# Top-k threshold search: counts on packed 16-bit digits by VectorE alone, and a mask for equal keys through an int8 code

**Profiler page.** The page is one execution under the profiler, slowest core; times in us unless marked ns, Lnnn a source line. Parts: engine busy times, 40 slices in busy tenths (PEclk is TensorE's granted clock), DMA queues, the critical chain, the costliest instruction groups (busy, mean ns, idle before and its releaser), DMA issues. The chain is left out here.

```text
span 6965.6 us, 109293 instructions
## 1 busy us (share of the span) xinstructions
PE 6170.4 (89%) x36862; PEld 3839.1 (55%) x36862; DVE 4272.6 (61%) x9687; ACT 4092.7 (59%) x6364; POOL 1750.0 (25%) x4379
## 2 busy tenths in 40 slices
PE   6999999799999999999999989798999699999960
PEld 2888888234444444444444455574555467767740
DVE  1555555698988888989999986544666510011027
ACT  0555555799998899999999987322333122222125
POOL 0111111253311223333333322001111133333335
PEclk8999999999999999999999999979999799999985
DMA  6111111000000000000000000333333388888888
GB/s 220 43 43 48 45 47 33 10 8 6 8 8 6 6 6 6 7 7 9 9 9 8 8 7 7 129 122 94 100 105 100 135 327 333 328 324 336 326 307 311
DMA packets 282078, 695.46 MB, mean 100 GB/s; under 512 B 105301, under 2 KB 151381, under 8 KB 241652
## 3 DMA queue, kind: packets, MB, share of 16 engines
q0 software_dynamic: 68256, 424.70, 16.5%
q1 hardware_dynamic: 210176, 251.94, 11.1%
q10 hardware_dynamic: 3190, 13.05, 0.5%
HBM read 552.03 MB, written 137.70 MB: 99 GB/s over the span
## 5 line engine op out<-in xcount | busy, mean ns | idle before, releaser
L1110 DVE TENSOR_SCALAR_CACHE_REDUCE at_junk<-at_key,at_thr 128x1376 int8<-128x1376 f32 (+50 forms) x990 | 1484.0, 1507 | 56.4 <-POOL at_thr L872 29.4
L906 ACT ACTIVATE at_junk<-at_key,at_thr 128x1056 int8<-128x1056 f32 (+48 forms) x990 | 1106.6, 1120 | 70.6 <-POOL at_thr L872 51.7
L1169 DVE CUSTOM_DVE_ANT_0 at_sm<-at_pS,at_drop 128x512 f32<-128x512 f32 (+3 forms) x1136 | 715.2, 646 | 119.8 <-PE at_pS L996 117.9
L996 PE MATMUL at_pS<-keep_KT,at_q 64*128 64x512 f32 (+3 forms) x2304 | 616.0, 611 | 85.2 <-DVE at_mx L1169 81.6
L1027 PEld LDWEIGHTS at_pT<-keep_ident,at_sm 128*128 128x128 f32 x4224 | 463.0, 142 | 397.4 <-issue 363.9
L955 ACT ACTIVATE at_pt_sb<-at_pT 128x1024 f32<-128x1024 f32 (+2 forms) x576 | 547.2, 950 | 161.0 <-PE at_pT L1027 158.4
L1027 PE MATMUL at_pT<-keep_ident,at_sm 128*128 128x128 f32 x4224 | 592.3, 282 | 6.7 <-ACT at_sm L948 3.6
L1038 PE MATMUL at_pO<-at_pt_sb,keep_V 128*64 128x128 f32 x8448 | 594.8, 282 | 0.7 <-DVE at_oT L1182 0.7
L862 POOL TENSOR_SCALAR at_kk<-at_cnt_act 128x1 f32<-128x1 f32 x960 | 231.3, 241 | 1412.8 <-ACT at_junk L906 1314.1
L2197 DVE TENSOR_TENSOR ex_gu<-ex_pg,ex_sg 128x256 f32<-128x256 f32 x96 | 40.8, 425 | 878.8 <-ACT ex_sg L2179 878.8
L1007 PE MATMUL at_pD<-keep_IKT,at_iq 32*128 32x512 f32 (+3 forms) x2060 | 558.9, 619 | 8.8 <-ACT at_relu L930 8.1
(11 more groups left out here) (447 smaller groups left out, 10468.1 us busy)
## 6 DMA issues: line engine op xcount, KB each, us to landing
scratch_ys<-ex_y SPq DMA_DIRECT2D x96, 512.0 KB, 2.6
scratch_x<-mx_x SPq DMA_DIRECT2D x33, 512.0 KB, 6.5
scratch_h<-mx_h SPq DMA_DIRECT2D x33, 512.0 KB, 2.6
cb_x<-scratch_x SPq DMA_DIRECT2D x33, 512.0 KB, 5.5
pj_x<-in_x_prompt SPq DMA_DIRECT2D x32, 512.0 KB, 3.4
mx_x<-in_x_prompt SPq DMA_DIRECT2D x32, 512.0 KB, 5.8
out_y_prompt<-cb_out SPq DMA_DIRECT2D x32, 512.0 KB, 4.6
scratch_qT<-pj_qT SPq DMA_DIRECT2D x33, 384.0 KB, 2.5
```

Of the source, the lines that this page charges most:

```text
L906: e.activation(junk[:, used(t, at.start, at.stop)], src[:, at], ACT.Sign, bias=bias, scale=-1.0, accum_out=cA[:, x:x + 1]).then_inc(sem("c ...
L996: last = e.matmul(pS[:, kv, 0:w], Q[rows, t % 4, p, :], KT[rows, c * CUT:c * CUT + w], start=True, stop=True)
L1110: e.tensor_scalar(junk[:, used(t, 0, N)], src[:, 0:N], value, None, ALU.is_ge, ALU.add, accum_out=cD[:, x:x + 1]).then_inc(sem("found", t), 1)
L1169: e.tensor_tensor_reduce(sm[:, kv, at:at + w], pS[:, kv, 0:w], gone, -HD ** -0.5, -NEG, ALU.add, ALU.min, mx[:, pair(t, p) % 2, kv, c:c + ...
```

**Old kernel.**

- time, median of 3 runs: 6961.29 us (6954.81 to 6975.01)
- span of the profiled execution: 6965.6 us
- TensorE busy: 6170.4 us, 89%
- VectorE busy: 4272.6 us, 61%
- ScalarE busy: 4092.7 us, 59%
- GpSimd busy: 1750.0 us, 25%

**Computes.**

```python
def block(args):                                   # 128 queries
    scores = indexer_scores(iqb, iwb, ik)          # sum_h w[h] * relu(q_idx[h] . k_idx[s])
    scores = jnp.where((key_pos[None, :] <= qpos[:, None])[None], scores, -jnp.inf)
    _, idx = lax.top_k(scores, n_sel)              # n_sel = 256
    valid = idx <= qpos[None, :, None]
    return selected_attention(qb, gather_rows(k, idx), gather_rows(v, idx), valid)
```

**Patch.** The search's passes 0 to 31 are taken by VectorE alone, on a packed int16 copy of the digit that is searched: a new piece `pack` copies the high halves out, and `build` writes the low digits after the first 16 passes. A pass is now two instructions: a compare that writes 0x4300 or 0x4301 as int16 for each key, and a sum that reads pairs of these as one float32, adds two such floats and accumulates; one logit read is put between the two. GpSimd takes the two counts in a float apart again (five operations for three). Only the last pass is still shared with ScalarE. The mask is made through an int8 code (`under`), and worked in place in `drop`. The model of loads, and with it splits and fillers, is adapted. Cut to its core:

```diff
-        PIECES = [("pass", i) for i in range(16)] + [("spread", 0), ("build", 0)] + [("pass", i) for i in range(16, 33)]
+        PIECES = [("pack", 0)] + [("pass", i) for i in range(16)] + [("spread", 0), ("build", 0)] + [("pass", i) for i in range(16, 33)]
...
+        rate = lambda i: VECTOR if i == 32 else 0.51 * VECTOR
...
-            counts = sum(L(t) for t, i in shared) * VECTOR * SCALAR / (VECTOR + SCALAR)
-            fills.append(int(max(0.0, FILL * max((v + a) / 2 + counts, 1.6 * len(shared)) - pe) / ARRAY))
+            counts = sum(L(t) * rate(i) / 2 for t, i in passes)
+            fills.append(int(max(0.0, FILL * max((v + a) / 2 + counts, 1.6 * len(passes)) - pe) / ARRAY))
...
+                n_act = max(64 * round(N / 64 * min(max(share, 0.0625), 0.875)), 64) if i == 32 else 0
...
# GpSimd: decide(t, i)
-                    ch.link(e.tensor_scalar(dlt[:, x], cD[:, x], TOPK - 0.25 if alone(t) else kk[:, x], step, ALU.is_ge, ALU.mult))
-                    moved = e.tensor_scalar(thr[:, x], dlt[:, x], thr[:, x], -max(step / 2, 1.0), ALU.add, ALU.add)
+                    e.wait_ge(sem("thr", t), event(t, i + 1 if i < 16 else i + 2))
+                    ch.link(e.tensor_scalar(thrm[:, x], thr[:, x], -max(step / 2, 1.0), None, ALU.add))
+                    e.wait_ge(sem("found", t), found(t, i) + 1)
+                    ch.link(e.tensor_scalar(whole[:, x], cD[:, x], 256.0, ROUND, ALU.min, ALU.add))
+                    ch.link(e.tensor_scalar(whole[:, x], whole[:, x], -ROUND, -65535.0 / 65536, ALU.add, ALU.mult))
+                    ch.link(e.tensor_scalar(dlt[:, x], cD[:, x], whole[:, x], (TOPK - 0.25) / 65536, ALU.add, ALU.is_ge))
+                    moved = e.tensor_scalar(thr[:, x], dlt[:, x], step, thrm[:, x], ALU.mult, ALU.add)
...
# ScalarE: the mask's code
-                    e.activation(drop[:, half(t), used(t, 0, N)], key[:, half(t), used(t, 0, N)], ACT.Relu, bias=big[:, x], scale=-BIG).then_inc(s["under"], 1)
+                    e.activation(code[:, used(t, 0, N)], key[:, half(t), used(t, 0, N)], ACT.Relu, bias=over[:, x], scale=-1.0).then_inc(s["under"], 1)
...
# VectorE: a pass
-                def count(t, i, src, value, n):
-                    e.wait_ge(sem("thr", t), event(t, n))
-                    ch.ready()
-                    wait(e, sem("found", t), found(t, i))
-                    N, x = splits[t, i], side(t)
-                    e.tensor_scalar(junk[:, used(t, 0, N)], src[:, 0:N], value, None, ALU.is_ge, ALU.add, accum_out=cD[:, x:x + 1]).then_inc(sem("found", t), 1)
+                def compare(t, i):
+                    N, x = splits[t, i], slice(side(t), side(t) + 1)
+                    e.wait_ge(sem("thr", t), event(t, i + 1 if i < 16 else i + 2))
+                    ch.ready()
+                    ch.then(e.tensor_scalar(hit[:, used(t, 0, N)], digit[:, used(t, 0, N)], thr[:, x], float(HIT), ALU.is_ge, ALU.add))
+                def add_up(t, i):
+                    N, x = splits[t, i], slice(side(t), side(t) + 1)
+                    pairs = hit[:, used(t, 0, N)].bitcast(F32)
+                    ch.ready()
+                    wait(e, sem("found", t), found(t, i))
+                    e.scalar_tensor_tensor(pairs[:, 0:N // 4], pairs[:, 0:N // 4], -2.0 * HITS, pairs[:, N // 4:N // 2], ALU.add, ALU.add, accum_out=cD[:, x]).then_inc(sem("found", t), 1)
...
+                    if what == "pack":
...
+                        e.tensor_copy(digits, high).then_inc(sem("thr", t), 1)
...
# build
-                        e.scalar_tensor_tensor(keys, mark[:, used(t, 0, N)], 131072.0, low, ALU.min, ALU.add).then_inc(sem("thr", t), 1)
+                        ch.link(e.scalar_tensor_tensor(keys, hit[:, used(t, 0, N)].bitcast(BF16), 131072.0, low, ALU.min, ALU.add))
+                        e.tensor_scalar(digits, keys, 65536.0, -OFFSET, ALU.max, ALU.add).then_inc(sem("thr", t), 1)
...
# the mask's last two steps
-                        ch.then(e.scalar_tensor_tensor(mark[:, part], runs[:, part], need[:, me], mark[:, part], ALU.is_lt, ALU.mult))
-                    elif what == "join":
+                        ch.then(e.scalar_tensor_tensor(kept[:, part], kept[:, part], need[:, me], code[:, part], ALU.is_ge, ALU.is_lt))
+                    elif what == "scale":
                         ch.ready()
-                        e.tensor_tensor(kept[:, every], mark[:, every], kept[:, every], ALU.subtract).then_inc(s["kept"], 1)
+                        e.tensor_scalar(kept[:, every], kept[:, every], BIG, None, ALU.mult).then_inc(s["kept"], 1)
...
# VectorE, each beat
                     for t, what, i in pieces:
-                        find(t, what, i)
-                        for one in left[:per]:
-                            read_logits(*one)
-                        del left[:per]
+                        now = left[:per]
+                        del left[:per]
+                        if what != "pass":
+                            find(t, what, i)
+                        elif i == 32:
+                            above(t)
+                        else:
+                            compare(t, i)
+                            for one in now[:1]:
+                                read_logits(*one)
+                            del now[:1]
+                            add_up(t, i)
+                        for one in now:
+                            read_logits(*one)
```

More of the change, by code:

```diff
@@ L662, in phase_attend @@
         r = sb("at_relu", [P, 3, 2, CUT])
-        key = sb("at_key", [P, 2, SEQ]); junk = sb("at_junk", [P, SEQ], mybir.dt.int8); mark = sb("at_mark", [P, SEQ], BF16); runs = sb("at_runs", [P, SEQ], BF16); drop = sb("at_drop", [P, 2, SEQ], BF16)
+        key = sb("at_key", [P, 2, SEQ]); digit = sb("at_digit", [P, SEQ], mybir.dt.int16); hit = sb("at_hit", [P, SEQ], mybir.dt.int16); code = sb("at_code", [P, SEQ], mybir.dt.int8); drop = sb("at_drop", [P, 2, SEQ], BF16)
         flips = sb("at_flips", [P, CUT], I32); causal = sb("at_causal", [P, P]); early = sb("at_early", [P, 3 * P], BF16)
@@ L667, in phase_attend @@
         oT = sb("at_oT", [P, P]); out = sb("at_out", [P, NKV, G, HD])
-        thr = sb("at_thr", [P, 2]); cD = sb("at_cnt_dve", [P, 2]); cA = sb("at_cnt_act", [P, 2]); kk = sb("at_kk", [P, 2]); dlt = sb("at_delta", [P, 2])
-        nb = sb("at_nb", [P, 2]); thr1 = sb("at_thr1", [P, 2]); big = sb("at_big", [P, 2]); eqv = sb("at_eqv", [P, 2]); need = sb("at_need", [P, 2])
+        thr = sb("at_thr", [P, 2]); thrm = sb("at_thr_low", [P, 2]); cD = sb("at_cnt_dve", [P, 2]); cA = sb("at_cnt_act", [P, 2]); kk = sb("at_kk", [P, 2]); whole = sb("at_whole", [P, 2]); dlt = sb("at_delta", [P, 2])
+        nb = sb("at_nb", [P, 2]); thr1 = sb("at_thr1", [P, 2]); over = sb("at_over", [P, 2]); eqv = sb("at_eqv", [P, 2]); need = sb("at_need", [P, 2])
         pD = pb("at_pD", [P, 2, CUT]); pS = pb("at_pS", [P, NKV, CUT]); pT = pb("at_pT", [P, NKV, CUT]); pW = pb("at_pW", [P, CUT]); pO = pb("at_pO", [P, CUT])
@@ L676, in phase_attend @@
         FILL = 0.7
+        HIT, ROUND = 0x4300, 1.5 * 2.0 ** 23
+        HITS = 128.0 + HIT / 65536.0
+        OFFSET = 98304.0
         STEPS = [[0], [1], *([30 - x, x] for x in (14, 13, 12, 11)), [31], [30], [29], [28], *([30 - x, x] for x in (3, 4, 5, 6, 7, 8, 9, 10)), [15], [2]]
@@ L687, in phase_attend @@
         width = lambda t, c: min(CUT, L(t) - c * CUT)
-        alone = lambda t: len(STEPS[STEP[t]]) > 2
         half = lambda t: STEP[t] % 2
@@ L701, in phase_attend @@
         event = lambda t, i: 35 * len(before(t)) + i
-        counted = lambda t, i: sum(1 if alone(x) else 34 for x in before(t)) + ((i >= 17) if alone(t) else i)
+        counted = lambda t, i: 2 * len(before(t)) + (i >= 17) + (i >= 34)
         found = lambda t, i: 33 * len(before(t)) + i
@@ L705, in phase_attend @@
         used = lambda t, a, b: slice(first(t) + a, first(t) + b)
-        PIECES = [("pass", i) for i in range(16)] + [("spread", 0), ("build", 0)] + [("pass", i) for i in range(16, 33)]
+        PIECES = [("pack", 0)] + [("pass", i) for i in range(16)] + [("spread", 0), ("build", 0)] + [("pass", i) for i in range(16, 33)]
         VECTOR, SCALAR = 1.042e-3, 0.834e-3
-        LOAD = {"spread": (0, 1), "build": (1, 0), "equal": (0.5, 0), "under": (0, 1), "scan": (2, 0), "excess": (1, 0), "join": (0.5, 0)}
+        LOAD = {"pack": (0.5, 0), "spread": (0, 1), "build": (1.5, 0), "equal": (0.5, 0), "under": (0, 1), "scan": (2, 0), "excess": (1, 0), "scale": (0.25, 0)}
+        rate = lambda i: VECTOR if i == 32 else 0.51 * VECTOR
         parts = lambda t, n: [(a, min(a + n, L(t))) for a in range(0, L(t), n)]
@@ L745, in phase_attend @@
                     due(base + 4, "mask", (t, what, 0))
-            pieces = [(t, *x) for t in group_of(k - 2) for x in [("scan", x) for x in parts(t, 1024)] + [("excess", x) for x in parts(t, 2048)] + [("join", 0)]]
```

(89 more changed lines are left out.)

**Effect.** Change in run time: +6.6%.

The changed kernel takes 7432.06 us (median of four runs) against 6968.15 us: a ratio of 1.0659 (95% interval 1.0633 to 1.0685), slower by 464 us. The last query rows of the attention stage leave PSUM at 4894 us instead of 4427, so all of it is lost in that stage.

What follows compares the result with a forecast made beforehand. The prediction took VectorE as the limit in the attention stretch: 125 us of added work less 175 us of idle time gave -50 us. It forecast 6910 us, 8 in 10 between 6780 and 7080.

Steps and rivals of the forecast that it cites:

- 125 us of added VectorE work: Attention stretch: 960 passes at 1.6 us against 1.5 (+90 us), plus packing, less smaller savings, add about 125 us.
- 175 us of VectorE's idle time that was to go: Attention stretch: with ScalarE free and fewer fillers in TensorE's queue, VectorE's idle 294 us shrinks by about 175 us.
- The step that failed: GpSimd's threshold chain: grows from three operations to five per pass, update alone 390 ns, but is mostly covered.
- the lengths of VectorE's new instructions: VectorE's search passes: compare 0.80 us and sum 0.80 us over the mean 2240 keys; packing twice, 41 us each.
- The rival named in the prediction: VectorE's 16-bit compare at only half rate: 0.58 us more in each of 960 passes, about 7400 us; slower 0.31.

**Why the prediction was wrong.**

The prediction was 50 us faster, from 125 us of added VectorE work and 175 us of VectorE's idle time that was to go. Measured: 464 us slower (1.0659, interval 1.0633 to 1.0685), outside its range of 6780 to 7080 us.

**The main cause: VectorE waits for GpSimd's threshold chain.** VectorE's idle time that the threshold ends rose from 29 to 455 us, and with the chain cut from five operations to two, and nothing else undone, the kernel took 7023 us instead of 7432. (That kernel decides by half of the count, so it shows where the time goes and is not one to use.) VectorE's own busy time in the stage grew by 35 us only. Over the kernels that were run, time above the kernel before goes with that wait:

| kernel | wait for the threshold, us | time above before, us |
|---|---|---|
| before | 29 | 0 |
| changed, two operations in the chain | 48 | 63 |
| changed, two operations, filler lengths of before | 48 | 112 |
| before, five operations per pass | 105 | 102 |
| changed, four operations (no second one) | 227 | 222 |
| changed, four operations (no low threshold) | 310 | 292 |
| changed, with the filler lengths of before | 452 | 450 |
| changed | 455 | 464 |

The column holds VectorE's wait alone. With five operations in the old kernel ScalarE, which counts there too, waited for the threshold as well, 159 us instead of 52. The row of the short chain with the old filler lengths shows that not all of the time goes with this wait.

**The step that failed** is the sentence that the other tile's pass and the logit reads "mostly cover" the chain of five. It gave the chain no term in the sum, and the one length that it named, 390 ns for the update, was taken beside the old count. The old count left GpSimd alone: two operations added to the old kernel took 227 and 213 ns and cost 102 us of time. Both instructions of the new pass hold GpSimd off while they run (an operation of 0.30 us took 0.96 beside the sum, one of 0.21 us took 1.11 beside the compare), so five operations take 2204 ns in sum, where the five in the old kernel (its three and the two added) take 1399; the shortest of each line add up to nearly the same, 1183 and 1154 ns. In the round of two passes that the timeline shows, the two tiles' chains fill all of its 5.1 us, and there is no cover left.

Length alone cost 102 us, the new pass with a short chain 63 us, both together 464: about 300 us come only when the two meet. How the 300 divide between the held-off operations and the new pass's other timing wasn't separated by a run. An estimate from that one round speaks for the hold-off: its low thresholds (0.44 and 1.11 us, 0.21 when undisturbed) and its longer delta (0.96 us against 0.30) were held off for 1.8 us together. Without that the two chains would need 3.3 us, less than the 3.95 us that VectorE works in the round. The hold-off moves, though: with the low threshold taken out the kernel took 7252 us, with the second half of the split taken out 7183, and other operations were held off more instead. It had been expected that taking out the low threshold, the operation held off most, gives back most; it gave back less.

**The second step that failed:** the idle time of VectorE was to shrink by more than half once ScalarE was free and TensorE had fewer fillers. With the short chain both were so (fillers 266 us instead of 431), and it didn't: VectorE's waits for TensorE's matmuls (logits, transposed outputs, summed outputs) were 164 + 94 + 54 = 312 us, against 118 + 106 + 79 = 303 before. What ends them is work that TensorE has to do in any case. With the old filler lengths put back as well they were 352 us, so fillers add to them, but taking fillers away didn't halve them; why they stayed is open. In rows, before and then with the short chain (waits: us in total, times, longest):

```profile
DVE at_sm L1169 <- PE at_pS L996: 117.9, 144, 3.9
DVE at_out L1198 <- PE at_pT L1045: 105.8, 106, 4.1
DVE at_oT L1182 <- PE at_pO L1038: 78.6, 69, 5.0
```

```profile
DVE at_sm L1174 <- PE at_pS L990: 164.2, 180, 5.1
DVE at_out L1203 <- PE at_pT L1039: 94.0, 74, 4.2
DVE at_oT L1187 <- PE at_pO L1032: 54.1, 54, 5.0
```

So even with the short chain the change doesn't pay: 7023 us, 0.95% above before.

**What held:** the lengths of VectorE's new instructions. The compare took 810 ns (0.80 us was estimated) and the sum 739 (0.80); the two packings took 40 us each (41 was estimated). What they add to VectorE's work was put too high all the same, 125 us against a busy time that grew by 35. The rival named in the prediction, a compare at the half rate that would end near 7400 us, gives nearly the measured time by a mechanism that didn't happen: 3840 keys took 1.22 us, where the half rate would be 2.2.

**What didn't matter:** the fillers and the clock. The granted clock fell from 0.98 to 0.90 in the stage, which tempts one to blame it; with the filler lengths of before put back it was 0.93 and the time 7410 us. With the short chain the time was 7023 us at 0.95, and with both edits 7073 us at 0.97: a higher clock and a longer time.

**What to carry to other kernels.**

A small engine's chain between two steps of a loop is priced by what the big engine runs beside it: before moving a loop's work to another form of instruction, ask whether that form leaves the small engine alone, and take its lengths under the new neighbours, not the old. When work leaves an engine, count the waits by what ends them, and don't expect those to shrink that end at work the engine keeps: here 165 us of fillers went, and the 303 us of waits for TensorE's matmuls became 312. A time that agrees with a rival's number says nothing for the rival until its own row does.

**What the runs showed of the hardware.**

- GpSimd operations on one element per partition take 190 to 300 ns when undisturbed, and up to the whole length of a VectorE instruction beside them: 1.11 us beside a 16-bit compare of 1.09 us, 0.96 us within a sum of two float streams (1.02 us). Beside a running sum in the mask (L1159, a scan of 1024 elements):

```profile
2504.44 2.28 DVE L1159 TENSOR_TENSOR_SCAN at_drop<-at_drop 128x1024 bf16<-128x1024 bf16 x1
```

```profile
2504.47 2.27 POOL L868 TENSOR_SCALAR at_whole<-at_cnt_dve 128x1 f32<-128x1 f32 x1 [3.22 <-DVE at_hit L1113]
```

an operation that takes 0.22 us elsewhere took 2.27. Beside the counting instruction with an accumulator they keep their length, here in the kernel before:

```profile
2498.82 3.61 DVE L1110 TENSOR_SCALAR_CACHE_REDUCE at_junk<-at_key,at_thr 128x3264 int8<-128x3264 int16 x1
```

```profile
2500.74 0.19 POOL L862 TENSOR_SCALAR at_kk<-at_cnt_act 128x1 f32<-128x1 f32 x1 [2.19 <-ACT at_junk L906]
```

- The Trainium skill's page "SBUF — State Buffer", section "Who interferes with whom", says that a VectorE instruction in a two-port mode contends with GpSimd, and that whichever of the two issues first has the shared pair of ports for its whole instruction while the other blocks. Whether the 16-bit compare runs in such a mode no trace shows; that GpSimd waits beside it does the 1.11 us. The same section says that a VectorE instruction with two inputs in SBUF contends with a GpSimd instruction that reads SBUF. The trace agrees: 0.96 us within the sum. And it names the form of `tensor_scalar` that also writes out its accumulator as one that can't enter the two-port modes. The trace agrees with that too: 0.19 us within a count of 3.61.

- A 16-bit compare from SBUF to SBUF takes about 0.26 ns for each further key (3840 keys in 1.22 us, 768 in 0.42).
